# Seven products for the gate and pool projections, two whole feed-forward tiles instead of three, and another VectorE order in a convolution stage

### Which function is being tuned?

```python
        # first block, both layers
        h = _rmsnorm(x, norm_ffn[layer])
        gu = h @ ffn_w_gu[layer]
        x = x + (jax.nn.silu(gu[..., :FFN_HIDDEN]) * gu[..., FFN_HIDDEN:]) @ ffn_w_down[layer]
...
def even_project(h, w_in, conv_w, a_log, dt_bias):      # second block, layer 0; tokens and context
    proj = h @ w_in
    qkv, z, gates, pool_in = jnp.split(proj, [QKV_W, QKV_W + V_W, QKV_W + V_W + 4 * DN_HEADS], axis=-1)
    qkv = jax.nn.silu(dw_conv(qkv, conv_w)).astype(jnp.float32)     # three taps along the tokens
...
    beta = jax.nn.sigmoid(gates[:2])
    log_decay = -jnp.exp(a_log) * jax.nn.softplus(gates[2:] + dt_bias)
    return q, k, v, z, beta, log_decay, pool_in
```

### What was edited?

`HEAD` goes from 3 to 2, so 20 hidden tiles go by seven products, and the places of the modulation parts, weight fetches and deltas move with it. In the convolution stage gate tiles 0 and 1 stay whole and the other six tiles, in pairs, go by seven products with weight sums on GpSimd and additions on VectorE. The context norm's sums move between the products, the third q tile's projection ahead of the gate products, and VectorE's convolutions are interleaved in another order with the context norm and the gates, whose reciprocal becomes a step of its own. The first exponential table of the delta chain is called for ahead of it, and one of three filler multiplications moves ahead of `chunk_ends`.

```diff
 class GatedUnits:
-    HEAD = 3
+    HEAD = 2
...
                 for n in range(mod.parts):
-                    if n in (3, 4, 5) or n >= 9 and n % 3 == 0:
-                        t = n + 2 if n < 6 else n // 3 + 5
+                    if n in (2, 3) or n >= 6 and n % 3 == 0:
+                        t = n + 3 if n < 6 else n // 3 + 5
                         gated0.slots[t].fetch(sp, a["gu0"][t])
                     mod.fetch(sp, n, ada)
...
                 def ada_between(q, i):
-                    n = 4 + 3 * q + i
+                    n = 2 + 3 * q + i
                     if n < mod.parts:
                         mod.part(pe, n)
-                    elif q == 16 and i == 0:
+                    elif q == 17 and i == 0:
                         mod.turn(pe)
...
                     for n in range(1, len(gate.units)):
                         gate.multiply(v, n)
-                        if n <= 4:
-                            gate.differ(v, n - 1)
+                        for i in {1: (0, 1), 2: (2,), 3: (3,)}[n]:
+                            gate.differ(v, i)
...
                     for q in range(gate.quads):
                         gate.quad_multiply(v, q)
-                        if q % 2 == 0:
+                        if q % 2 == 1:
                             gate.pair_differ(v, q // 2 + 1)
...
+    def prime(self, a):
+        a.activation(self.k.norm_cols[:, 3, 0:1], self.k.eps, ACT.Exp)
...
         v.tensor_tensor(self.back, self.back, self.same, ALU.add).then_inc(self.dve.sem, 1)
+
+    def invert(self, v):
         self.seen(v, "safe")
         v.reciprocal(self.back, self.back).then_inc(self.dve.sem, 1)
...
+    def differ(self, v):
+        t1, t2, t3, t4 = self.deltas
+        after(v, self.norm.shifted, KT - 1)
+        v.tensor_tensor(t1, self.tokens(0, 1), self.tokens(0, 0), ALU.subtract).then_inc(self.differed.sem, 1)
+        v.tensor_tensor(t3, self.tokens(1, 1), self.tokens(0, 1), ALU.subtract).then_inc(self.differed.sem, 1)
...
+    def sum_weights(self, g, q):
...
+        g.tensor_tensor(s1, self.block(q, 1, 0), self.block(q, 1, 1), ALU.add).then_inc(self.summed.sem, 1)
...
+    def quad_products(self, pe, q, between):
...
+        def product(i, weights, tokens):
+            for c in range(4):
+                m = pe.matmul(self.quad_bank(q, i), weights[:, c * P:(c + 1) * P], tokens[:, c, :], start=(c == 0), stop=(c == 3))
+            m.then_inc(self.formed.sem, 1)
+            if i % 2:
+                between(3 * q + i // 2)
...
+        product(0, self.block(q, 0, 0), self.tokens(0, 0))
...
+        product(1, s2, t2)
...
+        product(2, self.block(q, 1, 0), t3)
...
+        product(3, s1, t1)
...
+        product(4, self.block(q, 0, 1), self.tokens(1, 0))
...
+        product(5, s4, self.tokens(1, 1))
...
+        product(6, self.block(q, 1, 1), t4)
...
+    def quad_adds(self, v, q):
+        (low0, high0), (low1, high1) = ([self.zp_half(q, i, s) for s in range(2)] for i in range(2))
...
+        v.tensor_tensor(high0, self.quad_bank(q, 1), low0, ALU.add).then_inc(self.quad.sem, 1)
...
             @block.tensor
-                for n in range(8):
+                for n in conv.whole[0:4]:
                     conv.unit(pe, n)
-                for n in range(8, 16):
+                for q in range(conv.QUADS):
+                    conv.quad_products(pe, q, ctx_sums)
+                for n in range(16, 19):
                     conv.unit(pe, n)
-                    ctx_norm.sum(pe, 0, n - 8)
-                for n in range(16, 18):
-                    conv.unit(pe, n)
+                after(pe, conv.quad, 7 * conv.QUADS - 1)
                 gates.products(pe, ready)
...
-                for n in range(18, 36):
+                for n in range(19, 36):
                     if n > 32:
                         conv.unit(pe, n, lambda: spreads(4 * (n - 33) + 2))
+                    elif n == 19:
+                        conv.unit(pe, n, lambda: gates.sum_strips(pe))
                     else:
                         conv.unit(pe, n)
-                    if n == 18:
-                        gates.sum_strips(pe)
...
+                        stay_busy(k, pe, 1, 1)
                         c.chunk_ends(pe)
-                        stay_busy(k, pe, 1, 3)
+                        stay_busy(k, pe, 1, 2)
...
             @block.scalar
                 for n in range(30, 36):
                     conv.silu(e, n)
+                c.prime(e)
...
             @block.vector
-                for t in range(KT):
+                for t in range(2):
                     norm.restore(v, t)
+                conv.differ(v)
+                for t in range(2, KT):
+                    norm.restore(v, t)
+                for q in range(conv.QUADS):
+                    conv.quad_adds(v, q)
                 gates.pick_rows(v)
                 conv.zero_edges(v)
                 ctx_norm.full_gain(v)
                 ctx_norm.factor(v, 0)
-                for t in range(KT):
+                for t in range(2):
                     ctx_norm.out(v, 0, t)
                 v.wait_ge(masks_in.sem, masks_in.at(0))
-                for n in range(16, 18):
-                    conv.conv(v, n)
+                conv.conv(v, 16)
+                for t in range(2, KT):
+                    ctx_norm.out(v, 0, t)
+                conv.conv(v, 17)
+                conv.conv(v, 18)
                 gates.split(v)
-                conv.conv(v, 18)
+                conv.conv(v, 19)
                 gates.ratios(v)
-                conv.conv(v, 19)
+                conv.conv(v, 20)
+                gates.invert(v)
+                conv.conv(v, 21)
                 gates.softplus(v)
-                conv.conv(v, 20)
-                conv.conv(v, 21)
-                gates.rates(v)
                 conv.conv(v, 22)
                 conv.conv(v, 23)
+                gates.rates(v)
+                conv.conv(v, 24)
                 gates.sums(v)
-                conv.conv(v, 24)
+                conv.conv(v, 25)
                 gates.totals(v)
-                conv.conv(v, 25)
```

More of the change, by code:

```diff
@@ L1671, in ada_rows @@
                     for g in range(mod.GROUPS):
[L1672 removed]
+                        if (mod.PARTS * (g + 1) - 3) // 3 == q:
                             mod.keep(v, g)
[L1674 removed]
+                    if q == 17:
                         mod.add(v)
@@ L3366, with __init__ @@
 class Convolved:
-    def __init__(self, k, ring, h, norm, ctx_norm, zp, lat, ctx, taps):
+    QUADS = 3
+    def __init__(self, k, ring, h, norm, ctx_norm, zp, lat, ctx, taps, deltas, sums):
+        self.deltas, self.sums = deltas, sums
         self.k, self.h, self.norm, self.ctx_norm, self.zp, self.lat, self.ctx, self.taps = k, h, norm, ctx_norm, zp, lat, ctx, taps
@@ L3375, in __init__ @@
         n = len(self.units)
-        self.done = Turns(k.flag("projected"), n)
-        self.kept = Turns(k.flag("projection_copied_act"), 16)
+        self.whole = [u for u, (kind, t, _) in enumerate(self.units) if kind != "zp" or t < 2]
+        self.nth = {u: m for m, u in enumerate(self.whole)}
+        self.done = Turns(k.flag("projected"), len(self.whole))
+        self.kept = Turns(k.flag("projection_copied_act"), 4)
+        self.differed = Turns(k.flag("token_deltas"), 4)
+        self.summed = Turns(k.flag("weight_sums"), 4 * self.QUADS)
+        self.formed = Turns(k.flag("quad_product"), 7 * self.QUADS)
+        self.first = Turns(k.flag("quad_first"), self.QUADS)
+        self.quad = Turns(k.flag("quad_steps"), 7 * self.QUADS)
         self.tapped = Turns(k.flag("projection_copied_dve"), 3 * (n - 16))
@@ L3380, in __init__ @@
         self.silued = Turns(k.flag("gated_silu"), n - 16)
-        self.slots = [ring.place((self.done, 8 + 2 * i + 1)) for i in range(4)]
-        self.slots += [ring.place((self.done, self.index[("lat", 2 * i + 1, None)])) for i in range(6)]
+        self.slots = [ring.place((self.done, 3))] + [ring.place((self.formed, 7 * q + 6)) for q in range(self.QUADS)]
+        self.slots += [ring.place((self.done, self.nth[self.index[("lat", 2 * i + 1, None)]])) for i in range(6)]
     def fetch(self, sp, i, zp, qkv):
@@ L3412, in keep, with tokens, block @@
         lo, hi = SPANS[s]
-        a.wait_ge(self.done.sem, self.done.at(n))
-        a.activation(self.zp[:, t, lo:hi], self.bank(n)[:, 0:HALF], ACT.Silu if t < 4 else ACT.Copy).then_inc(self.kept.sem, 1)
+        after(a, self.done, self.nth[n])
+        a.activation(self.zp[:, t, lo:hi], self.bank(n)[:, 0:HALF], ACT.Silu).then_inc(self.kept.sem, 1)
+    def tokens(self, i, j):
+        return self.h[:, 4 * i:4 * i + 4, j * HALF:(j + 1) * HALF]
+    def block(self, q, i, j):
+        at = (i * KT + 4 * j) * P
+        return self.slots[1 + q].buf[:, at:at + 4 * P]
@@ new lines, in quad_bank @@
+    def quad_bank(self, q, i):
+        return self.k.bank[:, 2 + (7 * q + i) % 4, 0:HALF]
+    def differ(self, v):
[3 more added lines that the diff above has]
```

(107 more changed lines are left out.)

20 lines of the change are left out of this document (12 added, 8 removed).

### What does the profiler show before the change?

The page is one execution under the profiler, slowest core; times in us unless marked ns, Lnnn a source line. Parts: engine busy times, 40 slices in busy tenths (PEclk is TensorE's granted clock), DMA queues, the critical chain, the costliest instruction groups (busy, mean ns, idle before and its releaser), DMA issues. The chain is left out here.

```text
span 2806.9 us, 36231 instructions
## 1 busy us (share of the span) xinstructions
PE 2728.1 (97%) x15236; PEld 1781.5 (63%) x15236; DVE 1136.7 (40%) x2213; ACT 520.7 (19%) x1156; POOL 536.2 (19%) x371
## 2 busy tenths in 40 slices
PE   8999999999999999999999999999989999998998
PEld 5444467777886445888888745788733338873333
DVE  2325533444412233444433175666232235652223
ACT  1424420000001133110000231434110010011011
POOL 1000003233342010244443110011010004431000
PEclk9999999999999999999999999999999999999999
DMA  8211025775222211222221400210399972238994
GB/s 266 92 44 57 30 90 211 270 269 205 84 84 100 90 72 45 91 78 88 72 83 41 175 29 20 82 33 10 126 368 421 421 315 75 92 118 357 420 421 200
DMA packets 70042, 431.21 MB, mean 154 GB/s; under 512 B 8202, under 2 KB 9017, under 8 KB 25720
## 3 DMA queue, kind: packets, MB, share of 16 engines
q1 hardware_dynamic: 65080, 412.56, 38.5%
q0 software_dynamic: 4800, 16.33, 1.7%
HBM read 422.41 MB, written 13.79 MB: 155 GB/s over the span
## 5 line engine op out<-in xcount | busy, mean ns | idle before, releaser
L467 PE MATMUL bank<-h,weight_ring 128*128 128x256 f32 x912 | 218.8, 383 | 1.1 <-DVE arena L391 1.0
L467 PEld LDWEIGHTS bank<-h,weight_ring 128*128 128x128 f32 x912 | 170.6, 190 | 36.8 <-issue 13.3
L1287 PE MATMUL bank<-h,weight_ring 128*128 128x512 f32 (+2 forms) x464 | 179.8, 539 | 0.6 <-DVE h L273 0.6
L3407 PE MATMUL bank<-h,weight_slots 128*128 128x256 f32 (+1 forms) x576 | 173.4, 457 | 7.1 <-DVE weight_slots L3434 6.3
L622 PE MATMUL bank<-arena,weight_ring 128*128 128x256 f32 x704 | 155.0, 379 | 0.0
L3407 PEld LDWEIGHTS bank<-h,weight_slots 128*128 128x128 f32 x576 | 108.4, 191 | 68.9 <-issue 48.2
L622 PEld LDWEIGHTS bank<-arena,weight_ring 128*128 128x128 f32 x704 | 133.7, 190 | 18.5 <-issue 0.4
L2862 PE MATMUL bank<-weight_slots,tokens_T 128*64 128x512 f32 x592 | 143.1, 598 | 2.1 <-issue 2.1
L467 PE MATMUL bank<-h,arena 128*128 128x256 f32 x608 | 143.6, 379 | 0.0
L1287 PEld LDWEIGHTS bank<-h,weight_ring 128*128 128x128 f32 (+1 forms) x464 | 84.8, 188 | 89.3 <-issue 86.0
L467 PEld LDWEIGHTS bank<-h,arena 128*128 128x128 f32 x608 | 115.6, 190 | 15.7
(11 more groups left out here) (556 smaller groups left out, 4494.5 us busy)
## 6 DMA issues: line engine op xcount, KB each, us to landing
arena<-in_ada_w SPq DMA_DIRECT2D x48, 1024.0 KB, 4.9
weight_ring<-in_gu SPq DMA_DIRECT2D x44, 1024.0 KB, 5.0
weight_slots<-in_w_up SPq DMA_DIRECT2D x42, 1024.0 KB, 26.0
weight_slots<-in_w_down SPq DMA_DIRECT2D x34, 1024.0 KB, 21.7
weight_slots<-in_w_gate SPq DMA_DIRECT2D x32, 1024.0 KB, 22.6
weight_ring<-in_w_gate SPq DMA_DIRECT2D x32, 1024.0 KB, 23.2
weight_ring<-in_w_down SPq DMA_DIRECT2D x30, 1024.0 KB, 24.0
weight_ring<-in_down SPq DMA_DIRECT2D x32, 704.0 KB, 4.2
```

Of the source, the lines that this page charges most:

```text
L467: m = pe.matmul(self.bank(q, i), weights[:, c * P:(c + 1) * P], tokens[:, c, :], start=(c == 0), stop=(c == 3))
L1287: m = pe.matmul(out, lhs, rhs, start=(c == 0), stop=(c == last - 1))
L3407: m = pe.matmul(self.bank(n)[:, 0:hi - lo], slot.buf[:, at:at + P], self.h[:, c, lo:hi], start=(c == 0), stop=(c == KT - 1))
```

### How fast was the old version?

| what | before |
|---|---|
| median of 3 runs | 2806.91 us (2806.54 to 2809.15) |
| profiled execution, its own time | 2808.67 us, span 2806.9 us |
| TensorE (PE) busy | 2728.1 us, 97% |
| weight loads (PEld) | 1781.5 us |
| VectorE (DVE) busy | 1136.7 us, 40% |
| ScalarE (ACT) busy | 520.7 us, 19% |
| GpSimd (POOL) busy | 536.2 us, 19% |
| granted TensorE clock, mean | 0.998 |

### What was predicted before the run?

TensorE, busy 97% of the span at full clock, was taken to bound the kernel; 3.5 + 5.2 + 5.3 + 0.5 = 14.5 us less on its path gave 2792.5 us, range 2788 to 2799.

### Faster or slower?

The edit saved 0.62% of the run time.

| what | before | after |
|---|---|---|
| median | 2807.28 us (6 runs, 2806.54 to 2810.22) | 2791.08 us (6 runs, 2788.96 to 2792.04) |
| ratio | | 0.9938, 95% interval 0.9928 to 0.9948 |
| profiled span | 2806.9 us | 2790.3 us |
| PE busy, matmul records | 2728.1 us, 15236 | 2714.6 us, 15196 |
| DVE busy | 1136.7 us | 1164.6 us |

The kernel became 16.2 us faster. The 40 matmul records that are missing are 20 multiplications (12 in the convolution stage, 4 in each feed-forward stage). TensorE's busy time falls by 13.5 us and its other time by 3.1 us.

A forecast was written before the change was run, and what follows sets the result against it.

The forecast's parts named there:

- the waits for VectorE: Projections around the gates: TensorE idles 1.34 and 5.00 us; with reordering about 1 us stays, 5.3 us less.
- the feed-forward part: Feed-forward stages: one tile in each of two layers goes by 28 multiplications instead of 32, 3.5 us less.
- Fewer multiplications in the convolution stage: Convolution stage: 128 multiplications become 116, at 0.432 us each, 5.2 us less.
- GpSimd's weight sums: Convolution stage: sums of about 5 us for a group of 12 us fit beneath the products.
- the two listed waits for a convolution: TensorE's idle 1.34 us ahead of one projection and 5.00 us ahead of another, because gate work precedes a convolution.
- The early exponential table: Table called for ahead of the delta chain: may give another 0.5 us.
- the first layer's third unit: Feed-forward: third unit wants the second half of the tokens at about 425 us, first tile written at 424.1; no wait.
- a later weight panel: Feed-forward weight fetches: the later panel stays several products ahead; no loss was counted for it.
- The other side: Seven products stall 1.5 us each on VectorE, late context norm costs gates 6 us; near 2812 us; slower 0.02.

### Why was the prediction right, and where it was not?

The kernel became 16.2 us faster (2791.08 us against 2807.28 us, ratio 0.9938); 2792.5 us had been forecast, 14.5 us less than 2806.9, within 2788 to 2799. The total is closer than its terms: the waits for VectorE were set 4.2 us too low, the feed-forward part 1.3 us too high, and 0.9 us net were lost to differences that the forecast left out. That these partly cancelled was luck.

**The main cause is the new order around the gates, with 9.5 of the 16.6 us between the profiled spans.** VectorE's convolutions stand in another place among its gate work and the context norm, ScalarE's gate work comes later, and on TensorE a third q projection stands ahead of the gate products. Read from the traces, VectorE's places give some 8 us of it (waits of 5.0 and 1.3 us and 1.7 us of slow clock) and the third q projection 1.3 us; no run took them apart. That order alone, on the kernel before, took the stretch from the first q projection to the first keys (TensorE's first products of the delta chain) from 138.89 to 129.36 us and the kernel from 2807.69 to 2797.33 us. With the order put back on top of the seven products the kernel took 2805.2 us against 2808.47 of the kernel before, so most of the gain was gone.

**Fewer multiplications in the convolution stage: right, 5.2 us.** The prediction had 12 of 128 multiplications fewer at 0.432 us. The projections ahead of q took 55.12 us instead of 60.31, 5.19 us less. The products started every 1.73 us, and the additions, copies and sums that VectorE, ScalarE and GpSimd got (27.9 us more busy time of VectorE, 30.8 of GpSimd over the whole kernel) stayed beneath them. One group of GpSimd's weight sums took 8.2 us and not the 5 us that had been forecast for each, and was still done before it was wanted.

**The waits for VectorE: right in kind, set too low.** The prediction took the two listed waits for a convolution, 6.3 us, expected one of about 1 us to stay and summed 5.3 us. The stretch gave 9.5 us. Three things were mis-sized. No wait stayed (+1.0). The gate products took 5.33 us before the change, from 1626.78 to the next projection at 1632.11, and 2.72 us after it. Of these 2.61 us the wait for a convolution makes 1.34, and 1.3 us was TensorE held up within the gate products by VectorE's context outputs, of which the trace lists 0.2 us as a wait. The context outputs don't come earlier now (they end 17.7 us behind the start of the first q projection, 16.6 us before the change); the gate products start later, behind a third q projection, 20.7 us and not 13.8 us behind it.

The third is the clock. The prediction took it as full throughout, as its mean of 0.998 suggests, but behind the longest wait it had fallen: the 16 records there took 8.83 us instead of 7.10 at a granted clock of 0.56, mostly the 1.2 GHz level, after 5.0 us without work. Fillers in that wait, which change nothing else, brought the clock to 1.00 and those records to 7.13 us, though the projection started no earlier. The Trainium skill, "TensorE: Matmul & The Clock Gate", section "Part 1: The HAM clock gate", says that an idle array is clocked at half rate until it has been busy again; the trace agrees (0.56 behind the wait, 1.00 with the fillers). By that rule a wait is priced with the slow work behind it: 5.0 + 1.7 us here.

**The early exponential table: right, 0.6 us against 0.5.** The way from the first keys to the chain's first products fell from 12.09 to 10.75 us, but that is two things. While the clock stayed at 1.00 it took 11.36 us without the early table and the moved filler (the kernel before with the new order alone) and 10.75 us with them. The other 0.7 us is the clock, which the prediction didn't count: it fell on this way in the trace of the kernel before and not in that of the changed one. Where it fell, the table gained nothing: 12.06 us in the changed kernel with table and filler taken back, 12.08 us in the changed kernel with both in place and the feed-forward stages of before. The clock fell there in four of eight traces, with the early table and without it, so these 0.7 us can't be put down to the change.

**Feed-forward: 2.2 us and not 3.5.** The multiplications went as counted: the second layer's stage got 1.72 us shorter. So did the first layer's third unit, which started without a wait. The step that failed is that a later weight panel does no harm since it stays several products ahead. The panel itself did: nothing in the stage waited for it. But modulation weights are now asked for 0.4 us behind it in the same queue, where it had been 4.5 us, and their median landing went from 4.9 to 6.7 us; TensorE waited 1.1 us for one part, and the first layer's stage gained 0.47 us only. With the modulation weights asked for first they landed in 5.2 us, there was no wait, and the stage took 720.6 us instead of 721.8. In one of three traces with the panel right ahead the wait didn't come either, so that the order sets the wait, and not only the landing, is likely and not certain.

**Nothing for the rest.** The prediction left the untouched code out; the profiled run lost 1.35 us there and 0.3 us at the start, 1.1 us of it in a wait for gathered tokens that lay between 1.4 and 3.2 us in all traces. The terms together, 5.2 + 9.5 + 0.6 + 0.7 + 2.2 - 1.6, make the 16.6 us between the profiled spans.

**The other side**, the way in which the prediction saw itself fail, was that the deltas, restores and additions would stall the seven products and make the context norm late for the gate products, and end near 2812 us. The products weren't held. The norm was late only with the old order: with the order of before and the seven products, the projection behind the gate products started 0.6 us later than in the kernel before, counted from the first q projection, TensorE's clock fell twice (16 records in 8.79 us, and 16 in 9.60, where 7.10 is usual), and the stretch from the first q projection to the first keys took 141.95 us, 3.1 us more than in the kernel before. The seven products need the new order: the order gives 9.5 us by itself and 12.6 us beside them.

### What carries over to other kernels?

When TensorE waits for another engine, price the wait with what stands behind it: look at the granted clock in the window behind it and at the time of equal groups, since here 5.0 us of waiting cost 6.7. A mean granted clock of 0.998 over a kernel hides such stretches, and where the clock fell in one of two traces, a difference between them isn't the edit's until a third says so. Before moving a fetch or the work that frees its buffer, look at what stands behind it in the same queue and how closely; its own lead may be ample while its neighbour's is not. Ahead of a long operation on an engine whose results free PSUM banks, let it first do the short ones that TensorE waits for; here the new order was worth more than taking 20 multiplications away.

### What was not expected of the hardware?

- Five microseconds without a matmul brought the granted clock to 0.50 to 0.56 for some 4 to 5 us, and in the run with the old order and the seven products a thinly filled stretch (3.91 us of 5.90 busy, around the gate products) stood ahead of a second fall, 8.79 us for a group of 7.10. The kernel before had 3.77 us busy of 5.30 in the same place and no fall, so a thin stretch can cost, but what decides it isn't shown.
- The same output of VectorE, 128x256 with two inputs, took 1130 ns on average after the change, 1250 before it, 1375 with the old order beside the seven products and 998 with the new order alone. Three of these eight outputs in the last of these, started beside GpSimd's pooling, took 4.23 us, and the three behind the pooling's end at 1627.64 took 1.26 us:

```profile
1623.69 4.23 DVE L2370 SCALAR_TENSOR_TENSOR h<-o,full_gain,gate_rows 128x256 f32<-128x256 f32 x3
1626.30 1.34 POOL L3547 TENSOR_TENSOR z_pool<-state,z_pool 128x512 f32<-128x512 f32 x1
1627.85 1.26 DVE L2370 SCALAR_TENSOR_TENSOR h<-o,full_gain,gate_rows 128x256 f32<-128x256 f32 x3
```

  In the kernel before and the changed one a single output came behind the pooling and took 0.47 us; with the old order beside the seven products none did. The Trainium skill, "GPSIMD Engine Reference", section "1. Specifications", says that the two engines share their SBUF interfaces and get in each other's way when VectorE has two SBUF inputs, which these outputs have; the trace agrees, with about 1.4 us for an output beside the pooling and 0.47 us behind it. No run took the pooling away, so the cause rests on these times within the traces.
